# Gating an expert's result by slot as it leaves its PSUM bank, and adding the closed sums straight to x

### Which function is being tuned?

```python
def expert_choice_ffn(x, w_router, w1, w3, w2):
    cap = EC_FACTOR * T // N_EXPERTS          # 16 context tokens, 32 latent tokens for each of 16 experts
    aff = jax.nn.softmax(jnp.einsum('btd,de->bte', x, w_router).astype(F32), axis=-1)
    gval, idx = lax.top_k(jnp.swapaxes(aff, 1, 2), cap)
    xs = jax.vmap(lambda xb, ib: xb[ib])(x, idx)
    hid = jax.nn.silu(jnp.einsum('becd,edf->becf', xs, w1)) * jnp.einsum('becd,edf->becf', xs, w3)
    yo = jnp.einsum('becf,efd->becd', hid, w2) * gval[..., None].astype(x.dtype)
    return jax.vmap(lambda ib, yb: jnp.zeros((T, D), yb.dtype).at[ib.reshape(-1)].add(yb.reshape(-1, D)))(idx, yo)

def trunk_layer(x, mod, lp, li, ctx):         # mod differs between context and latent tokens
    ...
    h2 = rmsnorm(x, lp['g_norm2']) * (1 + scale2) + shift2
    x = x + gate2 * expert_choice_ffn(h2, lp['w_router'], lp['w_e1'], lp['w_e3'], lp['w_e2'])
    return x, new_ctx
```

### What does the change do?

- The gate rows are no longer spread over all partitions. Two matmuls with a 64 column selector (selg: 16 columns for context slots, 48 for the rest) write one bank in the layout of an expert's result, and one ScalarE copy makes gslot of it. VectorE builds selg with two small copies ahead of the router's logits. SyncE's wait moves to the second of those matmuls.
- The copy of bank 7 to yo on ScalarE becomes a VectorE multiplication of bank 7 with gslot.
- The copy of an expert's columns to xcur moves from VectorE to ScalarE, and with it the wait for both engines' halves of the gathering.
- At the end of a layer each of the six closed banks is added to x by one operation. The six multiplications with the gate row are gone.

```diff
--- before.py
+++ after.py
@@ -121,7 +121,7 @@
     out += [(("row", 5, h), "act") for h in range(2)]
     out += [(("h2T", k), "dve" if k % 2 else "act") for k in range(KD)]
     out += [(("lgT",), "act"), (("lg",), "dve"), (("affT",), "act")]
-    out += [(("gb2", g, h), "act") for g in range(2) for h in range(2)]
+    out += [(("gb2",), "act")]
     out += [(("mk",), "act"), (("rank",), "dve")]
     return out
 
@@ -233,6 +233,8 @@
         rsb = at(abo, 2 * D).rearrange("p (i n) -> p i n", i=2)
 
         gbc = at(0, 2 * D).rearrange("p (g n) -> p g n", g=2)
+        gslot = at(0, HALF)
+        selg = at(HALF, 64)
         gtmp = at(2 * D, D).rearrange("p (i n) -> p i n", i=2)
         gsq = at(3 * D, D)
 
@@ -461,7 +463,7 @@
                 for s in (4, 5, 0, 1, 2, 3):
                     half(s, 0)
 
-                sp.wait_ge(big, BIG_AT[("gb2", 1, 1)] + 1)
+                sp.wait_ge(big, BIG_AT[("gb2",)] + 1)
                 for s in range(2):
                     for k in range(4):
                         rows4 = w_e1[li, 1, s * HALF:(s + 1) * HALF, :].rearrange("(p k) n -> k p n", k=4)
@@ -996,9 +998,9 @@
                     turn(b[0:NE, t * P:(t + 1) * P], aff[:, t, :], signal=big if t == NT - 1 else None)
 
                 pe.wait_ge(bias_row2, 16 * (li + 1))
-                for g in range(2):
-                    for h in range(2):
-                        gate_rows(bank(("gb2", g, h))[:, :], 1, g, h, big)
+                b = bank(("gb2",))
+                for h in range(2):
+                    mm(b[h * 64:(h + 1) * 64, :], selg[:, :], gaterow[:, 1, h * HALF:(h + 1) * HALF], signal=big if h else None)
                 pe.wait_ge(mask_ready, 1)
                 b = bank(("mk",))
                 for t in range(NT):
@@ -1383,10 +1385,8 @@
                 A(aff[:, :, :], aff[:, :, :], ACT.Exp).then_inc(aff_exp, 1)
                 b = grab(("affT",))
                 gave(("affT",), A(affT, b[0:NE, 0:T], ACT.Copy))
-                for g in range(2):
-                    for h in range(2):
-                        b = grab(("gb2", g, h))
-                        gave(("gb2", g, h), A(gbc[:, g, h * HALF:(h + 1) * HALF], b[:, :], ACT.Copy))
+                b = grab(("gb2",))
+                gave(("gb2",), A(gslot, b[:, :], ACT.Copy))
                 ahead(ACT.Silu)
                 b = grab(("mk",))
                 gave(("mk",), A(msk[:, :, :], b[:, 0:48].rearrange("p (t e) -> p t e", t=NT), ACT.Copy))
@@ -1395,29 +1395,29 @@
                 def gathered(e0, e1, turn_):
 
                     n = e1 - e0
-                    if e0:
-                        act.wait_ge(xc_ready, e0)
                     for k in range(0, KD, 2):
                         act.wait_ge(gath, KD * turn_ + k + 1)
                         A(XTe[:, k, 0:n, 0:CAP[0]], banks[6][:, 0:16 * n].rearrange("p (e c) -> p e c", e=n),
                           ACT.Identity, bias=modc[:, 2, k, 0:1], scale=gs[:, 1, k, 0:1])
                         A(XTe[:, k, 0:n, CAP[0]:CE], banks[6][:, 16 * n:48 * n].rearrange("p (e c) -> p e c", e=n),
                           ACT.Identity, bias=modc[:, 2, k, 1:2], scale=gs[:, 1, k, 1:2]).then_inc(gath_act, 1)
-
-                def one_expert(e):
+                    act.wait_ge(gath_act, KD // 2 * (turn_ + 1))
+                    act.wait_ge(gath_dve, KD // 2 * (turn_ + 1))
+
+                def one_expert(e, e0):
+                    act.wait_ge(h3_ready, e + 1)
+                    A(xcur[:, :, :], XT[:, :, bass.ds((e - e0) * CE, 64)], ACT.Copy).then_inc(xc_ready, 1)
                     act.wait_ge(h3_ready, e + 2)
                     A(hs, banks[6][:, :], ACT.Silu).then_inc(silu_ready, 1)
                     act.wait_ge(ht_ready, e + 1)
                     A(hidT[:, :, :], banks[6][:, :].rearrange("p (b n) -> p b n", b=4), ACT.Copy).then_inc(hts_ready, 1)
-                    act.wait_ge(yp_ready, e + 1)
-                    A(yo, banks[7][:, :], ACT.Copy).then_inc(yo_ready, 1)
 
 
                 A(yo, cst[:, 0:HALF], ACT.Copy, scale=0.0).then_inc(yo_ready, 1)
                 for turn_, (e0, e1) in enumerate(STAGES):
                     gathered(e0, e1, turn_)
                     with act.Fori(e0, e1) as e:
-                        one_expert(e)
+                        one_expert(e, e0)
                 act.drain().then_inc(done_act, 1)
                 act.wait_ge(layer_go, li + 1)
                 act.sem_inc(dummy_act, 1)
@@ -1831,6 +1831,8 @@
                 norm_rows(2, 3, fours=True)
                 modulate("h2T", 1)
                 dve.wait_ge(ssm_out, (li + 1) * 64)
+                step(V.tensor_copy(selg[:, 0:CAP[0]], c_("selb")[:, 0:CAP[0]]))
+                step(V.tensor_copy(selg[:, CAP[0]:64], c_("selb")[:, P:P + 64 - CAP[0]]))
                 b = grab(("lg",))
                 lg = b[:, 0:48].rearrange("p (t e) -> p t e", t=NT)
                 link(V.tensor_reduce(st[:, 0, 0:NT], lg, AX.X, ALU.max))
@@ -1890,13 +1892,9 @@
                                         banks[7][:, 16 * n:48 * n].rearrange("p (e c) -> p e c", e=n),
                                         gs[:, 1, k, 1:2], modc[:, 2, k, 1:2], ALU.mult, ALU.add).then_inc(gath_dve, 1)
                     settle()
-                    dve.wait_ge(gath_dve, KD // 2 * (turn_ + 1))
-                    dve.wait_ge(gath_act, KD // 2 * (turn_ + 1))
 
 
                 def one_expert(e, e0):
-                    dve.wait_ge(h3_ready, e + 1)
-                    V.tensor_copy(xcur[:, :, :], XT[:, :, bass.ds((e - e0) * CE, 64)]).then_inc(xc_ready, 1)
                     dve.wait_ge(sg_ready, e + 1)
                     for t in range(NT):
                         ins = V.tensor_scalar(sgs[:, t, :], iota, pos[:, t, bass.ds(e, 1)], aff[:, t, bass.ds(e, 1)],
@@ -1906,6 +1904,8 @@
                     V.tensor_tensor(hid.rearrange("p n b -> p (n b)"), hs, banks[7][:, :], ALU.mult).then_inc(hid_ready, 1)
                     dve.wait_ge(sg_ready, e + 2)
                     V.tensor_copy(sgT.rearrange("p t c -> p (t c)"), banks[6][:, 0:T]).then_inc(sgs_ready, 1)
+                    dve.wait_ge(yp_ready, e + 1)
+                    V.tensor_tensor(yo, gslot, banks[7][:, :], ALU.mult).then_inc(yo_ready, 1)
 
                 for turn_, (e0, e1) in enumerate(STAGES):
                     gathered(e0, e1, turn_)
@@ -1916,12 +1916,11 @@
                     for h in range(2):
                         dve.wait_ge(closed, 2 * t + h + 1)
                         cols = slice(h * HALF, (h + 1) * HALF)
-                        link(V.tensor_tensor(gtmp[:, h, :], banks[2 * t + h][:, :], gbc[:, min(t, 1), cols], ALU.mult))
-                        ins = V.tensor_tensor(x[:, t, cols], x[:, t, cols], gtmp[:, h, :], ALU.add)
+                        ins = V.tensor_tensor(x[:, t, cols], x[:, t, cols], banks[2 * t + h][:, :], ALU.add)
                         if h:
                             ins.then_inc(x_final, 1)
                         else:
-                            link(ins)
+                            step(ins)
                 dve.wait_ge(x_final, NT * (li + 1))
                 dve.sem_inc(dummy_dve, 1)
                 dve.drain().then_inc(done_dve, 1)
```

### What does the profiler show before the change?

One profiled execution on the slowest core, in us unless ns is written; L12 is line 12 of the kernel. 1 busy time (PEld: TensorE's weight loads), 2 busy tenths in 40 slices (PEclk: granted clock), 3 DMA queues, 4 the chain that ended last, 5 costly groups with the idle time before them and its releaser, 6 DMA issues. The chain is left out here.

```text
span 2050.9 us, 19731 instructions
## 1 busy us (share of the span) xinstructions
PE 1898.4 (93%) x7758; PEld 872.0 (43%) x7758; DVE 481.5 (23%) x1257; ACT 357.3 (17%) x922; POOL 50.0 (2%) x91
## 2 busy tenths in 40 slices
PE   5999999999899999898879999999897999989987
PEld 3464444455433433332345544444554333334322
DVE  1033224453410100100120512253534001001002
ACT  2123222421210100100021231224113001001000
POOL 2100000000300000000000000000000000000000
PEclk8999999998999999999989999999898999999999
DMA  9141113244689999999951411134436999999996
GB/s 378 62 165 71 45 59 124 74 181 199 228 346 420 422 428 428 429 427 429 421 201 64 173 62 62 42 123 164 167 123 246 371 429 422 429 429 427 428 429 269
DMA packets 65476, 532.98 MB, mean 260 GB/s; under 512 B 6688, under 2 KB 6816, under 8 KB 41344
## 3 DMA queue, kind: packets, MB, share of 16 engines
q1 hardware_dynamic: 62256, 527.59, 62.9%
q0 software_dynamic: 3152, 4.47, 0.6%
HBM read 529.16 MB, written 2.88 MB: 259 GB/s over the span
## 5 line engine op out<-in xcount | busy, mean ns | idle before, releaser
L586 PE MATMUL bank<-ring,hT 128*128 128x512 f32 (+2 forms) x1440 | 598.9, 570 | 2.5 <-DVE hT L1487 2.5
L586 PE MATMUL bank<-ring,scr 128*64 128x512 f32 (+1 forms) x2176 | 528.6, 598 | 43.2 <-DMA ring<-in_w_e 25.8
L586 PE MATMUL bank<-scr 128*64 128x512 f32 (+6 forms) x2048 | 437.8, 520 | 7.9 <-DVE dsm L1763 4.7
L586 PEld LDWEIGHTS bank<-ring,hT 128*128 128x128 f32 x1440 | 268.6, 191 | 271.5 <-issue 265.4
L586 PEld LDWEIGHTS bank<-ring,scr 128*64 128x64 f32 (+1 forms) x2176 | 175.9, 142 | 366.9 <-issue 309.5
L586 PEld LDWEIGHTS bank<-scr 128*64 128x64 f32 (+3 forms) x2048 | 183.4, 164 | 260.1 <-issue 251.7
L1906 DVE TENSOR_TENSOR scr<-scr,bank 128x512 f32<-128x512 f32 x32 | 22.0, 687 | 640.3 <-ACT scr L1409 640.3
L595 PE MATMUL bank<-cst,scr 128*128 128x128 f32 (+1 forms) x530 | 94.4, 294 | 41.6 <-ACT scr L1411 24.9
L595 PEld LDWEIGHTS bank<-cst,scr 128*128 128x128 f32 (+1 forms) x530 | 63.0, 159 | 103.6 <-issue 76.1
L1409 ACT ACTIVATE scr<-bank 128x512 f32<-128x512 f32 x32 | 19.1, 597 | 480.4 <-PE bank L586 480.4
L586 PE MATMUL bank<-ring,csw 128*32 128x512 f32 x384 | 55.8, 722 | 33.3 <-DMA ring<-in_w_ada 19.8
(11 more groups left out here) (216 smaller groups left out, 1055.9 us busy)
## 6 DMA issues: line engine op xcount, KB each, us to landing
ring<-in_w_e SPq DMA_DIRECT2D x124, 2048.0 KB, 18.6
scr<-in_w_e SPq DMA_DIRECT2D x64, 2048.0 KB, 17.4
ring<-in_w_ada SPq DMA_DIRECT2D x24, 2048.0 KB, 9.7
ring<-in_w_in SPq DMA_DIRECT2D x20, 2048.0 KB, 7.8
ring<-in_w_br SPq DMA_DIRECT2D x8, 1024.0 KB, 7.1
ring<-in_w_out SPq DMA_DIRECT2D x4, 2048.0 KB, 8.8
ring<-in_w_in SPq DMA_DIRECT2D x4, 1552.0 KB, 16.4
ring<-in_w_in SPq DMA_DIRECT2D x4, 1536.0 KB, 6.8
```

Source lines behind the costliest of these rows:

```text
L586: ins = pe.matmul(out, lhsT, rhs, start=start, stop=stop, **kw)
```

### How fast was the old version?

| what | before |
|---|---|
| time, median of 3 runs (lowest to highest) | 2050.94 us (2048.36 to 2054.0) |
| profiled execution, its own time | 2052.78 us |
| its span in the profile | 2050.9 us |
| TensorE matmuls busy | 1898.4 us (93%) |
| VectorE busy | 481.5 us (23%) |
| ScalarE busy | 357.3 us (17%) |
| HBM traffic | 532.98 MB, mean 260 GB/s |
| mean granted TensorE clock | 0.968 of full |

### What was expected?

Bounds: VectorE at layer ends, the mask's wait for ScalarE's gate copies and table load ahead of the experts, the weights' stream within them. 2050.9 - 8.4 - 2.2 + 0.6 = 2040.7 us, 8 in 10 between 2036.5 and 2045.5.

### Faster or slower?

Run time stayed within half a per cent, down by 0.46%.

| what | before | after |
|---|---|---|
| time, median of 6 runs each | 2050.41 us (2048.36 to 2054.0) | 2038.76 us (2034.74 to 2045.24) |
| ratio, 95% interval | | 0.9954 (0.9935 to 0.9973) |
| profiled execution, its own time | 2052.78 us | 2045.24 us |
| its span | 2050.9 us | 2043.5 us |
| VectorE busy, ScalarE busy | 481.5, 357.3 us | 482.6, 351.9 us |

The change made the kernel 11.65 us faster by the medians. The profiled execution is the slowest of the six, and its span is only 7.4 us shorter than the one of before. So the trace has to be read by stretches.

A forecast was written before the change was run, and what follows sets the result against it.

The forecast's parts named there:

- The last layer's end: End of layer 1, only VectorE working: six of twelve operations remain, so half of 8.4 us goes, 4.2 us.
- Layer 0's end: Layer 0 ends the same way and layer 1 can't begin before its x is final: another 4.2 us saved.
- Ahead of the experts: Router to expert 0: table load over before the mask, ranks sooner by 1.8 us in layer 1, 0.4 in layer 0; 2.2 us.
- the slower copy to xcur: First xcur of a layer, on ScalarE: slower by 0.2 us; with the last yo, 0.6 us given back in both layers.
- Within the experts: Expert loop: weights' stream is the bound, so copies changing engines are hidden; only last yo and first xcur show, 0.6 us.
- The clock as the way to a slower kernel: TensorE's clock rising only after expert 0's first two products would double their 13.95 us in one layer: near 2055 us.

### Why was the prediction right, and which of its terms were not?

The kernel takes 11.65 us less after the change (2050.41 to 2038.76 us), and 9.8 us less in a second timing. The forecast was 2040.7 us, 10.2 us less than 2050.9; its own terms (8.4 + 2.2 - 0.6) make 10.0 and 2040.9 us, a slip of 0.2. The main cause is the end of each layer, where VectorE alone works: it adds six banks to x instead of multiplying and adding twelve times. With the six multiplications put back into the changed kernel the time was that of the kernel before, ratio 1.0001 (0.9989 to 1.0013). With only the six multiplications left out of the kernel before, it was 2042.5 us against 2049.75.

- **The last layer's end, forecast 4.2 us.** From the last scatter (the matmuls that add the last expert's result into the banks) to the end of the span it went from 12.58 to 8.11 us, 4.5 us less. The twelve operations took 8.4 us, 0.70 each, since most of them waited for the one before. The six took 3.65 us, 0.61 each, since none waits. So VectorE gained 4.75 us, more than half of its time, and what follows its last addition took 0.3 us longer.
- **Layer 0's end, also forecast at 4.2 us.** This is the term that was mis-sized. From the last scatter to layer 1's first matmul it took 14.35, 13.82 and 14.27 us in three kernels with twelve operations, and 11.83 to 11.89 us in four profiles with six: 2.3 us. The prediction took it that layer 1 starts as soon as x is final. But four weight loads of 2048 KB keep the DMA engines at 410 GB/s until about 1032 us, and with the short end the engines are let into layer 1 at 1026.70, while that goes on. ScalarE's first operation, which reads only x, came 5.59 us behind GpSimd's, against 4.03 before and 2.67 us where the long end had outlasted the loads. With two of the four loads moved behind the layer's end the DMA engines were idle in time, ScalarE came after 3.23 us, and layer 0's end fell to 10.32 us. So the one profile of that kernel shows that loads in flight lengthen the gap. That the engines wait there for instructions, fetched by the same DMA engines, is argued from the traces: no operand of ScalarE's is missing, the two instruction queues move three packets (0.04 MB) ahead of its first operation, and these came 3.0 to 4.0 us behind GpSimd's start in the four profiles with six operations and all four loads in place, and 0.5 to 2.5 us behind it in the other four.
- The Trainium skill, "Runtime: NRT & Kernel Launch", section "Instruction fetch mechanics", says that a branch taken out of the current window forces a DMA fetch before execution can go on. By that rule the jump back to the layer loop's start pays for such a fetch each time. The traces agree: ScalarE, which jumps back, came 2.67 to 6.03 us behind GpSimd, whose code of layer 1 follows without a jump.
- The Trainium skill, "DMA: Bandwidth & Descriptors", section "Queues, rings and completion order", says that a DMA engine takes turns between queues, a packet at a time. A fetch would then be slowed by queued loads but would not have to wait for all of them. The trace of the changed kernel agrees: the instruction packets moved between 1030 and 1031 us, while the loads still filled the DMA engines, and ScalarE started at 1032.60.
- **Ahead of the experts, forecast 2.2 us, with 0.4 us in two layers given back by the slower copy to xcur.** Net 1.8 us; the stretches from the router to expert 0 show 1.4 us, 45.15 to 43.80 in sum. The wait of the mask's copy shrank by 1.9 us in layer 1 (forecast 1.8) and by 0.2 us in layer 0 (forecast 0.4). But in layer 0 the four gate matmuls had brought the granted clock to 1.00, so that the product that makes the ranks took 1.06 us. With two gate matmuls the clock was 0.50 there and it took 1.89. So layer 0's stretch grew from 21.28 to 21.92 us while layer 1's fell from 23.87 to 21.88. The clock was named in the prediction as the way to the other side, at a much larger price, and this small price was not in the sum. With four gate matmuls and their copies in the changed kernel the stretches were 22.66 and 22.73 us.
- **Within the experts, forecast as hidden.** With only the copies exchanged between ScalarE and VectorE in the kernel before, the time was 2049.67 us against 2049.75. The copy to xcur took 0.62 us for 0.43, the 0.2 us more that were estimated. What it costs in all, forecast at 0.6 us with the copy of the last result, is too small for these runs.
- **The clock as the way to a slower kernel.** In both profiles of the changed kernel it did not come about: the clock was back at 1.00 before expert 0, whose first two products took 13.95 us as before. A small form of it does occur: in the kernel with two of the loads moved, and in the one with four gate matmuls again, the clock fell back behind the start of expert 0 in layer 1, to 0.72 in the mean of 6 us, and the two products took 15.65 us, 1.7 us more. They did not double.

The terms that the runs can show come to 8.3 us (6.8 at the layer ends and 1.4 to 1.5 ahead of the experts), 1.7 us less than the forecast terms. The medians, 11.65 and 9.8 us, came out on both sides of the forecast 10.2, so its closeness to them is partly luck. The 1.5 to 3.4 us between are not pinned on a part of the change, and they are not clear of noise: the intervals of the two ratios reach from 5.5 to 13.3 us and from 6.4 to 14.6. In the same kernel the runs lie up to 14.5 us apart, and they go with the mean granted clock: for the kernel before, 2044.0 us at 0.976 and 2053.2 at 0.968. Layer 1's mixers, which the change leaves alone, took 523 to 529 us, and the clock in their first 20 us goes along with that. A shorter idle time ahead of them may help that clock; five profiles with a short end (523.0 to 528.7 us) and three with a long one (528.1 to 528.7) don't settle it.

### What carries over to other kernels?

Work that stands at the end of a stage, on one engine while the others wait, is paid in full. Work moved from there into a loop whose copies are hidden cost nothing that these runs could show, so look for factors that can be applied per item inside the loop. When such an end is shortened, look at what else the next stage's start waits for: here half of one layer's gain was lost while the next layer's own weight loads kept the DMA engines busy, and 1.5 us of it came back when two of the four loads were moved. Where runs of one kernel differ by as much as the change is worth, compare stretch by stretch over several profiles, not span by span.

### What did the runs show of the hardware?

- Taking matmuls off an otherwise idle stretch can lengthen the stretch. With the four gate matmuls of the kernel before the granted clock rose while they ran in three stretches (4.6 us for the four, 21.3 us for the stretch) and only behind them in three others (6.3 and 23.9 us). With two of them, seven of eight stretches were 21.8 to 21.9 us long, with the clock at 0.50 until the gathering; the eighth, 21.1 us, began with the clock still up.
- The start of a loop's next pass cost ScalarE 2.67 to 6.03 us, counted from the first instruction of GpSimd, which doesn't jump. The gap was 5.59 to 6.03 us where 410 GB/s of loads ran on for 3.5 us and more, 3.43 and 4.03 us where they ended within 2 us, and 2.67 us where they had ended.
